# Hybrid SSD and attention trunk: four cores with 64 tokens each in place of eight with 32

## What was changed

Only even cores work: an odd core leaves by a branch on its number. A working core has 64 tokens, in two column groups of 64; its output half is two tiles of 512 columns a group. A wide chunk of 1 MB now carries two row tiles of 1024 columns, where it carried one of 2048. The order of wide chunks between the tall ones is a little thinner, and all of PA comes behind the tall products, with its four parts in order. The low parts of the split weights are written to a buffer as long as the ring; the C product streams 67 columns in place of 105; small vectors and layer-norm parameters arrive already spread over the partitions; attention runs in four units in place of two, the SSD mixing matrices are twice as wide.

```diff
+ACTIVE = 4
-OWN = SEQ // CORES
+OWN = SEQ // ACTIVE
 QUADS = P // OWN
 QUAD_W = D_MODEL // QUADS
+TILE = 512
+TILES = QUAD_W // TILE
+PER = 2
...
-LIGHTS_PER_GROUP = 12
-LIGHTS_LAST_GROUP = 8
+LIGHTS = [11, 11, 10, 10, 10, 10, 10, 10]
...
+def wide_order():
+
+    order = [(w, c) for w in range(W_PA) for c in range(WIDE_CHUNKS[w])]
+    n = PART_K // PER
+    order += [(W_PA + m, n * p + c) for p in range(PARTS) for m in range(TILES) for c in range(n)]
+    n = KT // PER // TILES
+    order += [(W_O + m, n * h + c) for h in range(TILES) for m in range(TILES) for c in range(n)]
+    return order + [(w, c) for w in range(W_GU, len(WIDE_CHUNKS)) for c in range(WIDE_CHUNKS[w])]
...
         ring = sbuf("ring", RING)
+        w_lo = sbuf("w_lo", RING, dtype=F32R, at=ring_place)
...
-        w_lo = sbuf("w_lo", 2, HALF, dtype=F32R)
...
+        ctx.enter_context(nc.If(nc.partition_id() % 2 < 1))
         block = ctx.enter_context(nc.Block())
...
                 weights = chunk_here(c)
-                for j in range(QUADS):
-                    mm = pe.matmul(wide(w)[OWN * j:OWN * j + OWN, first:first + n], stationary(w, k), weights[:, n * j:n * j + n],
-                                   start=k == 0 and not begun, stop=last, skip_group_check=begun)
+                for i in range(PER):
+                    for j in range(QUADS):
+                        at = n * (QUADS * i + j)
+                        mm = pe.matmul(wide(w)[OWN * j:OWN * j + OWN, first:first + n], stationary(w, PER * k + i), weights[:, at:at + n],
+                                       start=k == 0 and i == 0 and not begun, stop=last and i == PER - 1, skip_group_check=begun)
                 mm.then_inc(chunk_used, 1)
...
-                        mm = pe.matmul(bank[:, 0:3 * (REACH + OWN)], weights[:, P * k:P * k + P],
-                                       x_own[:, k:k + 1, :].to_broadcast([P, 3, REACH + OWN]),
+                        mm = pe.matmul(bank[:, 0:REACH + OWN], weights[:, P * k:P * k + P], x_own[:, k, :],
                                        start=k == 0, stop=k == KT - 1)
...
     maps = []
-    for core in range(CORES):
...
+    for core in range(ACTIVE):
...
+        maps += [here] * (CORES // ACTIVE)
```

More of the change, by code:

```diff
@@ L127, in add @@
         steps.append((kind, c, t, details))
-    wide = [(w, k) for w, n in enumerate(WIDE_TILES) for k in range(n)]
+    wide = wide_order()
     at = [0]
@@ L165, in schedule @@
         extra[g + 1, 2 if g < SSD_GROUPS - 1 else 1].append(("y", (g,), 0))
[L166 to L175, removed]
+    for p in range(PARTS):
+        last = p == PARTS - 1
+        extra[2 * p + 2, 1 if last else 3].append(("y_norm", (p,), 0))
+        extra[2 * p + 2, 2 if last else 5].append(("y_turn", (p,), 1))
+    for m in range(TILES):
+        extra[1, 0].append(("q_turn", (m,), 1))
+    for u in range(4):
+        extra[1 + u, 1].append(("scores", (u,), 1))
+        extra[1 + u, 2].append(("probs", (u,), 0))
+        extra[1 + u, 4].append(("p_turn", (u,), 1))
+        extra[2 + u, 0].append(("attend", (u,), 1))
     for g in range(SSD_GROUPS):
@@ L188, in schedule @@
                 add("tall_split", *following)
-            group = LIGHTS_PER_GROUP if g < SSD_GROUPS - 1 else LIGHTS_LAST_GROUP
-            lights(group * (f + 1) // FEATS - group * f // FEATS)
-    rest = W_PA * KT + KT - at[0]
+            lights(LIGHTS[g] * (f + 1) // FEATS - LIGHTS[g] * f // FEATS)
+    part = TILES * PART_K // PER
+    rest = len([w for w, c in wide if w < W_O]) - part - at[0]
     for f in range(3):
@@ L195, in schedule @@
             add(kind, *details, turns=turns)
[L196 to L199, removed]
-    add("residual", W_O)
-    lights(KT // 4)
-    add("merge", turns=1)
-    lights(KT)
+        if f < 2:
+            lights(rest // 2)
+    lights(part)
+    half = KT // PER // TILES
+    add("merge", 0, turns=1)
+    add("residual", W_O)
+    lights(half)
+    add("residual", W_O + 1)
+    lights(half)
+    add("merge", 1, turns=1)
+    lights(2 * half)
     add("norm", 0, turns=1)
-    add("x1_turn", turns=1)
+    add("x1_turn", 0, turns=1)
+    lights(half)
+    add("x1_turn", 1, turns=1)
+    lights(half)
     for r in range(len(HIDDEN_ROUNDS)):
-        lights(KT + KT // 2)
-        if r == len(HIDDEN_ROUNDS) - 1:
+        lights(KT // PER)
+        if r < len(HIDDEN_ROUNDS) - 1:
+            lights(2)
+        else:
             add("residual", W_DOWN)
-        lights(KT // 2)
+            lights(2)
         add("h_turn", r, turns=1)
-    lights(WIDE_TILES[W_DOWN])
+        lights(KT // PER - 2)
+    lights(KT_H // PER - KT // PER)
+    add("residual", W_DOWN + 1)
+    lights(WIDE_CHUNKS[W_DOWN + 1])
     add("norm", 1, turns=1)
@@ L223, in chunk_cols @@
         if W_GU <= w < W_DOWN:
-            return QUADS * HIDDEN_ROUNDS[(w - W_GU) // 2]
-        if w == W_DOWN and k >= KT_H - 1:
-            return QUADS * LAST_COLS[k - KT_H + 1]
+            return PER * QUADS * HIDDEN_ROUNDS[(w - W_GU) // 2]
+        if w == W_DOWN + 1 and k >= KT_H // PER - 1:
+            return PER * QUADS * LAST_COLS[k - KT_H // PER + 1]
     return CHUNK
@@ L292, in hybrid_trunk @@
         cst, feat = pack[:, 0:K_WIDTH], pack[:, K_WIDTH:K_WIDTH + F_WIDTH]
+        small = pack[:, K_WIDTH + F_WIDTH:PACK]
         x_own = sbuf("x_own", KT, REACH + OWN)
@@ L417, in weights_of, with lo_of @@
             return ring[:, at:at + width]
+        def lo_of(c):
+            n, at, width = places[c]
+            return w_lo[:, at:at + width]
         def wait_wide(eng, w):
-            wait_chunk(eng, chunk_of["wide", w, WIDE_TILES[w] - 1])
+            wait_chunk(eng, chunk_of["wide", w, WIDE_CHUNKS[w] - 1])
         def wait_turn(eng, t):
@@ L468, in _ @@
             sp_eng.dma_start(x_raw[:].rearrange("p n k t -> p (n k t)"), a["x_win"]).then_inc(x_landed, 16)
-            params = places[chunk_of["wide", W_PA, 0]][0]
+            mixer_done = chunk_of["tall", SSD_GROUPS - 1, FEATS - 1]
+            params = places[chunk_of["wide", W_PA, 3 * PART_K // PER]][0]
             for n in range(len(loads)):
@@ L473, in _ @@
                 if n == params:
[L475 to L478, removed]
+                    wait_chunk(sp_eng, mixer_done)
+                    sp_eng.dma_start(ln_par[:].rearrange("p n c -> p (n c)"), a["ln_rows"]).then_inc(params_landed, 16)
+            for m in range(TILES):
+                cols = slice(TILE * m, TILE * m + TILE)
+                sp_eng.wait_ge(ln_out, TILES + m + 1)
                 sp_eng.dma_start(out[:, cols], res[:, cols]).then_inc(out_stored, 16)
@@ L530, in stationary @@
                     return x_own[:, k, REACH:REACH + OWN]
[L531 to L537, removed]
+                if W_PA <= w < W_O:
+                    return y_t[:, k // PART_K, k % PART_K, :]
@@ L539, in wide_chunk @@
+                src = yatt_t if w < W_PA else merged_t if w < W_GU else x1_t if w < W_DOWN else hidden_t
+                return src[:, k // QUADS, OWN * (k % QUADS):OWN * (k % QUADS) + OWN]
             def wide_chunk(c, w, k):
-                last = k == WIDE_TILES[w] - 1 or w == W_DOWN and k >= KT_H - 1
+                last = k == WIDE_CHUNKS[w] - 1
                 if w == W_Q and k == 0:
                     pe.wait_ge(x_own_ready, 1)
-                if k == 0 and w >= 2 and w not in (W_O, W_DOWN):
+                if k == 0 and w >= 2 and w not in (W_O, W_O + 1, W_DOWN, W_DOWN + 1):
@@ L544, in wide_chunk @@
                     wait_wide_taken(pe, w - 2)
                 if w == W_PB and k == 0:
-                    for u in range(2):
+                    for u in range(4):
                         wait_turn_taken(pe, turn_of["attend", u])
[L548 to L558, removed]
+                if w == W_PA and k % (PART_K // PER) == 0:
+                    wait_turn_taken(pe, turn_of["y_turn", k * PER // PART_K])
+                if w == W_O and k % (M_BLOCKS // TILES) == 0:
+                    wait_turn_taken(pe, turn_of["merge", k // (M_BLOCKS // TILES)])
@@ L559, in wide_chunk @@
+                if w == W_GU and k % (M_BLOCKS // TILES) == 0:
+                    wait_turn_taken(pe, turn_of["x1_turn", k // (M_BLOCKS // TILES)])
+                if w == W_DOWN and k % (TILE // P) == 0:
+                    wait_turn_taken(pe, turn_of["h_turn", k // (TILE // P)])
+                begun = w in (W_O, W_O + 1, W_DOWN, W_DOWN + 1)
+                n = HIDDEN_ROUNDS[(w - W_GU) // 2] if W_GU <= w < W_DOWN else TILE
                 first = 0
-                if w == W_DOWN and k >= KT_H - 1:
-                    piece = k - KT_H + 1
-                    first, n, k = sum(LAST_COLS[:piece]), LAST_COLS[piece], KT_H - 1
+                if w == W_DOWN + 1 and k >= KT_H // PER - 1:
+                    piece = k - KT_H // PER + 1
+                    first, n, k = sum(LAST_COLS[:piece]), LAST_COLS[piece], KT_H // PER - 1
+                    last = True
@@ L573, in residual @@
                 wait_wide_taken(pe, w - 2)
```

(152 more changed lines are left out.)

259 lines of the change are left out of this document (129 added, 130 removed).

## The program it belongs to

```python
proj = x @ w_in                       # z, xbc, dt, q, k, v, ga, gb
xbc = silu(causal_conv4(xbc))         # xs (4096), B and C (8 groups x 128)
dt = softplus(dt + dt_bias)
y = ssd_chunked(xs, dt, -exp(a_log), B, C) + d_skip * xs
y_ssd = groupwise_rms(y * silu(z)) * ssd_norm_w
y_att = sliding_window_sink_attention(q, k, v, sinks)   # own chunk of 64 and the one before
m = sigmoid(ga) * (y_ssd @ w_pa) + sigmoid(gb) * (y_att @ w_pb)
x = layer_norm(ALPHA * x + m @ w_o)
x = layer_norm(ALPHA * x + swiglu(x, w_gu, w_down))     # hidden width 5632
```

## The kernel as it stood

| what | value |
|---|---|
| device time, median | 1047.61 us |
| the profiled execution: its span on the slowest core | 1052.0 us |
| spans of the 8 cores | 1046.4 to 1052.0 us |
| mean granted TensorE clock, two dies | 0.831, 0.836 |
| PE busy, whole kernel | 733.7 us (70%) |
| of it wide products with `merged_t` / with `yatt_t` | 25.5 / 15.6 us |
| DVE busy / ACT busy | 281.5 / 203.6 us |
| DMA of one core | 351.99 MB, mean 335 GB/s |
| share of the chain of waits: DMA / PE | 70% / 21% |

### Its profile

One profiled execution on the slowest core, in us unless ns is written; L12 is line 12 of the kernel. 1 busy time (PEld: TensorE's weight loads), 2 busy tenths in 40 slices (PEclk: granted clock), 3 DMA queues, 4 the chain that ended last, 5 costly groups with the idle time before them and its releaser, 6 DMA issues.

```text
span 1052.0 us, 10387 instructions; the slowest of 8 cores (1046.4 to 1052.0 us)
## 1 busy us (share of the span) xinstructions
PE 733.7 (70%) x4459; PEld 374.4 (36%) x4459; DVE 281.5 (27%) x482; ACT 203.6 (19%) x300; POOL 48.1 (5%) x101
## 2 busy tenths in 40 slices
PE   2778898989998998989876646445555555554545
PEld 0345566666765676666641101000100011100001
DVE  2234554637464554455540001000000000000001
ACT  2234332435244433234320000000000000000000
POOL 1000000000000000000000000000000000000000
PEclk9989899999998999999997666876566766766777
DMA  9999999999999999999999999999999999999996
GB/s 279 339 335 336 338 334 339 340 339 337 341 340 332 336 343 340 339 341 339 339 326 340 341 343 343 344 343 345 342 339 340 339 336 342 342 341 336 343 340 214
DMA packets 25629, 351.99 MB, mean 335 GB/s; under 512 B 2856, under 2 KB 3244, under 8 KB 3564
## 3 DMA queue, kind: packets, MB, share of 16 engines
q1 hardware_dynamic: 13544, 183.81, 51.8%
q0 software_dynamic: 12032, 167.52, 46.7%
q10 hardware_dynamic: 8, 0.01, 0.0%
HBM read 351.06 MB, written 0.26 MB: 334 GB/s over the span
## 4 chain that ended last, share of the span: by engine, by line
DMA 70%; PE 21%; DVE 4%; ACT 3%; issue 2%; SPq 0%; DVEq 0%; ACTq 0%
DMA ring_sb<-weights 70%; PE wide_ps L566 8%; PE tall_ps L599 7%; PE tall_ps L601 3%; DVE w_lo_sb L1076 2%; ACT w_hi_sb L787 2%; DVE conv_sb L963 1%; PE tall_ps L657 1%; PE turn_ps L635 0%; PE tall_ps L659 0%; PE tall_ps L658 0%; PE turn_ps L524 0%; DVE proj_sb L950 0%; DVE conv_sb L956 0%; ACT L825 0%
## 5 line engine op out<-in xcount | busy, mean ns | idle before, releaser
L599 PE MATMUL tall_ps<-x_hl_sb,w_hi_sb 128*128 128x512 f32 x640 | 242.4, 418 | 37.1 <-DVE w_lo_sb L1076 37.1
L566 PE MATMUL wide_ps<-ring_sb,x_t_sb 128*32 128x512 f32 (+1 forms) x768 | 140.5, 871 | 122.0 <-DMA ring_sb<-weights 121.2
L601 PE MATMUL tall_ps<-x_hl_sb,w_lo_sb 128*128 128x256 f32 x640 | 185.1, 289 | 0.0
L1076 DVE TENSOR_TENSOR w_lo_sb<-ring_sb,w_hi_sb 128x1024 fp32r<-128x1024 f32 (+1 forms) x98 | 115.7, 1213 | 213.0 <-ACT w_hi_sb L787 212.9
L599 PEld LDWEIGHTS tall_ps<-x_hl_sb,w_hi_sb 128*128 128x128 f32 x640 | 126.4, 197 | 102.1 <-issue 72.7
L787 ACT ACTIVATE w_hi_sb<-ring_sb 128x1024 fp32r<-128x1024 f32 (+1 forms) x98 | 98.5, 1042 | 152.7 <-DMA ring_sb<-weights 130.1
L601 PEld LDWEIGHTS tall_ps<-x_hl_sb,w_lo_sb 128*128 128x128 f32 x640 | 127.3, 199 | 0.0
L566 PE MATMUL wide_ps<-ring_sb,hidden_t_sb 128*32 128x512 f32 (+2 forms) x368 | 67.0, 862 | 60.8 <-DMA ring_sb<-weights 59.9
L566 PEld LDWEIGHTS wide_ps<-ring_sb,x_t_sb 128*32 128x32 f32 x768 | 26.2, 144 | 233.6 <-DMA ring_sb<-weights 185.4
L566 PE MATMUL wide_ps<-ring_sb,x_own_sb 128*32 128x512 f32 x640 | 86.0, 650 | 30.3 <-DMA ring_sb<-weights 30.3
L460 POOL DMA_DIRECT2D ring_sb<-weights x84 | 44.5, 530 | 978.6 <-PE wide_ps L566 735.5
(11 more groups left out here) (172 smaller groups left out, 431.6 us busy)
## 6 DMA issues: line engine op xcount, KB each, us to landing
ring_sb<-weights SPq DMA_DIRECT2D x78, 2048.0 KB, 24.2
ring_sb<-weights POOLq DMA_DIRECT2D x73, 2048.0 KB, 24.2
ring_sb<-weights POOLq DMA_DIRECT2D x8, 1536.0 KB, 24.5
ring_sb<-weights SPq DMA_DIRECT2D x7, 1536.0 KB, 24.9
ring_sb<-weights SPq DMA_DIRECT2D x2, 1792.0 KB, 22.5
x_raw_sb<-x_win SPq DMA_DIRECT2D x1, 2048.0 KB, 11.2
ring_sb<-weights SPq DMA_DIRECT2D x1, 1600.0 KB, 32.4
ring_sb<-weights SPq DMA_DIRECT2D x1, 1024.0 KB, 26.6
```

Of the source, the lines that this page charges most:

```text
L566: mm = pe.matmul(wide(w)[OWN * j:OWN * j + OWN, first:first + n], stationary(w, k), weights[:, n * j:n * j + n], start=k == 0 and not begu ...
L599: pe.matmul(bank, hi[:, cols], x.rearrange("p o t -> p (o t)"), start=m == 0 and k == 0, stop=False, skip_group_check=True)
L601: mm = pe.matmul(bank[:, 0:SEQ], lo[:, cols], x[:, 0, :], start=False, stop=m == 1 and k == KT // 2 - 1, skip_group_check=True)
L1076: V.tensor_tensor(w_lo[:, m, 0:n], weights[:, cols], w_hi[:, m, 0:n].bitcast(F32), ALU.subtract).then_inc(lo_done, 1)
```

## A guess before measuring

It took the kernel before as bound by its weights through DMA; after, a PE-bound tall stage to 573 us, then the remaining weights and 10 us of norm, 916 to 1109 in all. Near the middle, 1012, it predicted 1010 us, range 970 to 1065.

## On the chip

Change in run time: -4.9%.

The changed kernel takes 995.72 us (median of 5 runs, 990.4 to 1002.82) against 1047.61 us before (median of 5 runs, 1046.65 to 1049.91): the ratio is 0.951, with a 95% interval of 0.947 to 0.954.

A forecast was written before the change was run, and what follows sets the result against it.

The forecast's parts named there:

- bound by its weights throughout: Both halves of the kernel before: DMA engines 1.00 busy at 340 GB/s, PE busy 90% and then 53%.
- a lone core would get more than 340 GB/s: Weight reads: if a pair's two cores shared a memory, a lone one gets more than 340 GB/s, but not double.
- the middle between two times: Behind the tall stage: between 333 us by PE and 526 us at 340 GB/s; total 916 to 1109, middle 1012.
- the tall stage would turn from DMA to PE as its limit: Tall products: bound by PE and no longer by DMA, ending near 573 us.
- 355 us of other work plus 178 of wide products plus 40 of idle time: Tall stage: other PE work, 96 wide chunks at 1.85 us, and idle at its start and in small gaps.
- 179 MB and 10 us for the last norm: Behind the tall stage: 188 chunks less the ring's ten already there, 179 MB, then 10 us for the norm.
- PE would be 75 to 80% busy and the clock would rise: Last part: PE about 75 to 80% busy, clock up from 0.68; if it stayed there, the part takes 490 us.
- The strongest way to the other side: Whole kernel: own engines hold the rate at 340 GB/s, PE's longer tall stage is added, 1109 us; slower given 0.20.

## Looking back

### Why the prediction was right, and where its terms were off

The forecast was 1010 us, with a range of 970 to 1065; the measured time is 995.72 us. The main cause of the gain is that a core whose neighbour (the other core of its pair) is silent reads the weights at 428 GB/s in place of 340 to 343. The changed program with its odd cores at work took 1114.05 us, at 343 GB/s; with them silent it took 995.72: 118 us come from this alone. The price is mainly the doubled PE work for each weight: at shared rate the 64-token program took 1114 us against 1049 for the one with 32, which is 65 us more, and beside its tall products PE was busy 99.6 of 100 us and took in only 288 GB/s. (The new order of the chunks and the smaller changes are in these 65 us too; they were not taken apart.) What is left of the 118 is the 52 us measured, with the few us by which groups of runs differ. Taken in the other order the parts are larger: silent neighbours bring the old program 142 us (1048.6 to 906.8), and the 64-token work then costs 89 (906.8 to 995.7).

- The forecast said that the kernel before was bound by its weights throughout. Right: the old program with silent neighbours, its own work unchanged, fell from 1048.6 to 906.8 us, at 427 GB/s.
- It said that a lone core would get more than 340 GB/s if the two cores of a pair shared a memory, but not double. The direction was right, and that the pair shares, only a condition there, is now shown: cores 0, 1, 4 and 5 at work, in two whole pairs, took 1113.69 us at 343 GB/s, the same as all eight. The size was luck: the prediction took the middle between two times for the part behind the tall products, PE's own (333 us) and that at the old rate (526 us), which amounts to about 420 GB/s. Neither bound says what a lone core gets, and the middle came within 3% of the measured 428. The Trainium skill (HBM Reference, Specifications) puts a lone core near 425 GB/s; the trace agrees, with 428. The same section gives about 358 GB/s for each of two streaming cores; here it was 340 to 345, and the measurement decides.
- It said that the tall stage would turn from DMA to PE as its limit. Right: PE was busy 99.5 of 100 us there, at 297 GB/s and a clock of 1.00. It put that stage's end at 573 us; PA began at 542.6 us on a quick core and 558.2 on the slowest. This is the term that was mis-sized: 355 us of other work plus 178 of wide products plus 40 of idle time. On the quick core PE was busy for 514.5 us up to 540, in place of 533, and idle for 25.5, in place of 40. A wide chunk cost 1.79 us, not 1.85, which is 6 us for the 96. PE's waits for the split weights in the SSD's products, 34.9 us in all on core 0 before the change, were 6.3 us after it. They shrank mostly because DMA was ahead, and not because of the longer buffer for the low parts: the old program with its old buffer and silent neighbours had 10.0 us of them on the same core.
- Behind the tall stage it counted 179 MB and 10 us for the last norm, 437 us in its forecast. Measured on the slowest core: 436 us at a mean of 421 GB/s, which is 184 MB, and 7 us: 443 us. The 179 MB are 188.7 MB of weights less ten chunks already in the ring (what the prediction calls 188 chunks is the number of MB; in chunks of 1.05 MB it is 180). They leave out 2.1 MB of layer-norm parameters, which now come already spread over the partitions, and reckon with a full ring, where by the 184 MB only some 7 MB had been read ahead (an estimate: 188.7 and 2.1, less 184). So on the slowest core the first part came 15 us earlier than forecast and the second took 6 us more.
- It said that behind the tall products PE would be 75 to 80% busy and the clock would rise. Right: the granted clock was 0.90 to 0.97 with PE about 80% busy, where it had been 0.67 to 0.70 at 52 to 54%. The feed-forward products therefore cost 169.4 us, not twice 140.5.
- The strongest way to the other side was that the core's own engines limit it to 340 GB/s, for 1109 us. That mechanism is false, but with the rate held down by the neighbour the time was 1114 us. So the way of adding up the stages was sound, and all hung on the one rate that no row of before could show.
- It gave no price to PA's move wholly behind the tall products, by which 94 wide chunks in place of 104 stand ahead of the last of them. That move costs: with 114 ahead, 18 of them PA's, the kernel took 989.01 us against 1001.06 with 94 on the same chip. On core 0 each of the 20 chunks moved ahead added 1.65 us where PE is the limit and took away 2.45 us where DMA is (33.0 and 49.0 us for 20). By these prices the 10 chunks that the change moved back cost it some 8 us, an estimate.

### What to carry to other kernels

Ask of a DMA-bound kernel on all cores whether the rate belongs to the core or to its pair: where it is the pair's, one core with twice the rows for each weight can beat two, as long as its own engines have the time (here the rate brought 118 us and the 64-token work cost 65). Sum such a kernel by stages, each at the larger of its PE time and its DMA time; a change of rate moves some stages from one limit to the other, and then the order of the work should be set anew: work that is cheap in the scarce resource of a stage belongs there. Compare core by core when the slowest core is not slow for the reason under study.

### What the runs showed of the hardware that was not expected

A pair moved some 686 GB/s together (2 x 343) but a lone core only 428: with one reader the limit is elsewhere than in what the two share. Doubling the readers of a pair brought 60% more in all.

A DMA share of 1.00 does not say that the engines move all they can. Behind the tall products the old program showed 1.00 at 343 GB/s with the neighbour reading, and 1.00 at 427 GB/s with it silent.

Single loads straggle. On the slowest core of the changed kernel one load, from 70.7 us on, took 38.84 us by the chain of waits, where the median of such loads is 18.2 to 18.3. Two windows of that core, around its landing (length, busy us of PE, PEld, DVE, ACT and POOL, then PEclk, DMA share, GB/s):

```profile
60.00:100.00 40.00, 30.24 (x118) 16.12 (x117) 14.84 (x20) 12.78 (x15) 1.05 (x2) 0.87 0.85 334
100.00:140.00 40.00, 35.16 (x187) 24.20 (x188) 24.72 (x48) 14.61 (x18) 1.58 (x3) 0.91 0.64 245
```

and the same windows of core 0, whose span was 14 us shorter:

```profile
60.00:100.00 40.00, 35.45 (x173) 21.54 (x172) 23.26 (x44) 15.91 (x19) 1.59 (x3) 0.96 1.00 407
100.00:140.00 40.00, 40.00 (x204) 26.25 (x204) 23.68 (x34) 15.70 (x22) 1.59 (x3) 0.96 0.73 265
```

PE was idle for 14.6 us between 60 and 140 us on core 6, and for 4.6 on core 0; the granted clock was lower there too (0.87 and 0.91 against 0.96). PA began 15.5 us later on core 6: in the stage that PE limits, the loss was not made up. Such lags are not even between the cores: in a later group of runs core 4 was the slowest in all four runs of the changed kernel, at 995.8 to 1000.6 us, while core 0 took 986.7 to 990.1. What delays these loads was not tried and stays open.
